# Masking row maxima by an added product, padding a contraction to 128 rows, and reordering GpSimd's work in a two-layer transformer block

## The edit

In M2 the diagonal unit gets a product over one row, a column of ones (`near`) against a row `far` of -1e30 for the first 64 queries and 0 for the rest, added to its last 64 key columns; VectorE then reduces each unit in one operation. In F `kT`, `qa` and the four split tiles have 128 rows instead of 97, the last 31 set to zero once. GpSimd's order in F is another: the first chunk's `front` of a head goes ahead of the previous head's last store and `tail`, and the next head's `front` ahead of `tail` of the first chunk; VectorE's `convolved` waits for an earlier output in addition.

```diff
@@ stage_max
+        far = st.sb("far", [1, P], BF16)
+        near = st.sb("near", [1, 64], BF16)
...
+                                    diagonal = causal and k0 + c + w == (t + 1) * P
                                     mm = nc.tensor.matmul(ps[slot][:, c:c + w], qb[:, k, t * P:(t + 1) * P],
-                                                          kb[:, k, k0 + c:k0 + c + w], start=True, stop=True)
+                                                          kb[:, k, k0 + c:k0 + c + w], start=True, stop=not diagonal,
+                                                          skip_group_check=True)
+                                    if diagonal:
+
+                                        mm = nc.tensor.matmul(ps[slot][:, c + w - 64:c + w], far[:], near[:], start=False,
+                                                              stop=True, skip_group_check=True)
...
+                nc.vector.memset(near[:], 1.0)
+                nc.vector.memset(far[:, 0:64], -1e30)
+                nc.vector.memset(far[:, 64:P], 0.0)
...
-                                if causal and k0 + kw == (t + 1) * P:
-
-                                    nc.vector.reduce_max(mx[0:64, at, piece], ps[slot][0:64, 0:kw - 64], AX_X)
-                                    nc.vector.reduce_max(mx[64:P, at, piece], ps[slot][64:P, 0:kw], AX_X).then_inc(m_done, 1)
-                                else:
-                                    nc.vector.reduce_max(mx[:, at, piece], ps[slot][:, 0:kw], AX_X).then_inc(m_done, 1)
+                                nc.vector.reduce_max(mx[:, at, piece], ps[slot][:, 0:kw], AX_X).then_inc(m_done, 1)
@@ stage_attention2_mlstm
-        kT = st.sb("kT", [QD + 1, S])
-        qa = st.sb("qa", [QD + 1, S])
+        kT = st.sb("kT", [P, S])
+        qa = st.sb("qa", [P, S])
         va = st.sb("va", [P, NT, VD + 1])
-        kh, kl, qh, ql = (st.sb(name, [QD + 1, 2, S], F32R) for name in ("kh", "kl", "qh", "ql"))
+        kh, kl, qh, ql = (st.sb(name, [P, 2, S], F32R) for name in ("kh", "kl", "qh", "ql"))
...
-                def head(h, k, last=False):
+                def head(h, k, first=False, last=False):
                     front(2 * h + 1)
+                    if not first:
+                        store(h - 1, 3)
+                        tail(2 * h - 1, 1)
                     store(h, 0)
                     if not last:
                         low(h + 1, 1 - k)
                     store(h, 1)
-                    tail(2 * h, 0)
                     if not last:
                         front(2 * h + 2)
+                    tail(2 * h, 0)
                     store(h, 2)
-                    store(h, 3)
-                    tail(2 * h + 1, 1)
...
+                store(MH - 1, 3)
+                tail(NT - 1, 1)
...
+                nc.vector.memset(qa[QD:P], 0.0)
+                nc.vector.memset(kT[QD:P], 0.0).then_inc(zeroed, 1)
+                dve.wait_ge(zeroed, 1)
                 nc.vector.memset(kT[QD:QD + 1], 1.0).then_inc(set_done, 1)
...
                 def convolved(n, a):
                     dve.wait_ge(xe_ready, n + 1)
+                    if not (isinstance(n, int) and n < 2):
+                        dve.wait_ge(o_ready, n - 1)
                     nc.vector.tensor_tensor(xc[:, a], cx[:], xe[:], ALU.mult).then_inc(xc_ready, 1)
```

More of the change, by code:

```diff
@@ L835, in _ @@
                 pe.sem_inc(b_free, 2)
+                pe.wait_ge(filled, 1)
                 with pe.Fori(0, heads // 2) as i:
@@ L2000, in stage_attention2_mlstm @@
         set_done = st.sem("set_done")
+        zeroed = st.sem("zeroed")
         c_loaded = st.sem("c_loaded")
@@ L2172, in _ @@
                 chain.at(3)
-                head(0, 0)
-                chain.at(15)
+                head(0, 0, first=True)
+                chain.at(12)
                 head(1, 1)
                 with pool.Fori(1, MH // 2 - 1) as i:
-                    chain.at(24 * i + 3)
+                    chain.at(24 * i)
                     head(2 * i, 0)
@@ L2180, in _ @@
                     assert chain.n == 24
-                chain.at(12 * (MH - 2) + 3)
+                chain.at(12 * (MH - 2))
                 head(MH - 2, 0)
                 head(MH - 1, 1, last=True)
+                store(MH - 1, 3)
+                tail(NT - 1, 1)
                 for k in range(2):
```

## The program it belongs to

```python
s = (jnp.einsum('bhqd,bkhd->bhqk', qn, k_nope)
     + jnp.einsum('bhqr,bkr->bhqk', qr, k_rope)).astype(jnp.float32) * scale
q_chunk = (blk * QBLK + jnp.arange(QBLK)) // CHUNK
mask = k_chunk[None, :] <= q_chunk[:, None]
s = jnp.where(mask, s, -1e30)
pr = jax.nn.softmax(s, axis=-1).astype(v.dtype)
return jnp.einsum('bhqk,bkhv->bhqv', pr, v)
...
xc = jax.nn.silu(_causal_conv(x_m, conv_w[i], conv_b[i]))
...
hm = _mlstm_chunkwise(mq, mk, mv, ig, fg).transpose(0, 2, 1, 3)
...
ml_out = ((hm.astype(x.dtype) + ml_skip[i] * xc) * jax.nn.silu(z)).astype(x.dtype)
```

## The kernel as it stood

| | |
|---|---|
| time, median of 3 runs | 4965.55 us (4960.58 to 4970.73) |
| profiled execution, its own time | 4966.59 us |
| its span, mean granted TensorE clock | 4964.7 us, 0.876 |
| TensorE busy | 4013.9 us (81%) |
| VectorE busy | 3062.4 us (62%) |
| ScalarE busy | 2189.0 us (44%) |
| GpSimd busy | 1210.5 us (24%) |
| stage M2, first to last product | 2409.3 to 2683.0 us |
| stage F, first to last of the low parts | 2791.1 to 3516.5 us |

### One profiled run, no edit

The page is one execution under the profiler, slowest core; times in us unless marked ns, Lnnn a source line. Parts: engine busy times, 40 slices in busy tenths (PEclk is TensorE's granted clock), DMA queues, the critical chain, the costliest instruction groups (busy, mean ns, idle before and its releaser), DMA issues. The chain is left out here.

```text
span 4964.7 us, 58560 instructions
## 1 busy us (share of the span) xinstructions
PE 4013.9 (81%) x18471; PEld 2955.9 (60%) x18471; DVE 3062.4 (62%) x4270; ACT 2189.0 (44%) x3845; POOL 1210.5 (24%) x1040
## 2 busy tenths in 40 slices
PE   6999787799997959977454587888797399999588
PEld 5887343466665848864101466666586277777466
DVE  4655888666665331113698477777434399999455
ACT  2221000688886222224100355555321178888455
POOL 0000300000000100000000356455100378888010
PEclk9999898899998979988555699889896599999799
DMA  3121411111002531124310332231352199999432
GB/s 121 59 70 50 131 46 30 39 25 24 23 22 85 169 131 61 61 64 113 94 36 2 95 78 65 64 74 52 108 177 90 58 401 415 414 413 414 147 126 94
DMA packets 245623, 588.37 MB, mean 119 GB/s; under 512 B 65267, under 2 KB 126777, under 8 KB 216941
## 3 DMA queue, kind: packets, MB, share of 16 engines
q1 hardware_dynamic: 194521, 312.42, 19.8%
q0 software_dynamic: 50976, 274.36, 14.8%
HBM read 460.27 MB, written 131.67 MB: 119 GB/s over the span
## 5 line engine op out<-in xcount | busy, mean ns | idle before, releaser
L1016 DVE TENSOR_TENSOR C_el<-C_e,C_eh 128x512 fp32r<-128x512 f32 (+1 forms) x544 | 373.7, 692 | 225.6 <-ACT C_eh L1048 224.3
L2284 DVE TENSOR_TENSOR F_el<-F_e,F_eh 128x512 fp32r<-128x512 f32 (+1 forms) x320 | 341.0, 1075 | 127.6 <-ACT F_eh L2423 120.7
L1047 ACT ACTIVATE C_e<-C_psS 128x512 f32<-128x512 f32 (+1 forms) x544 | 325.9, 599 | 118.7 <-PE C_psS L1067 82.9
L3157 DVE TENSOR_TENSOR X_wl<-X_w,X_wh 128x1024 fp32r<-128x1024 f32 x252 | 291.2, 1218 | 66.2 <-ACT X_wh L3092 66.2
L1048 ACT ACTIVATE C_eh<-C_psS 128x512 fp32r<-128x512 f32 (+1 forms) x544 | 321.0, 590 | 0.0
L656 DVE TENSOR_REDUCE B_mx<-B_ps 128x1 f32<-128x1024 f32 x256 | 296.3, 1217 | 21.2 <-PE B_ps L746 20.2
L2422 ACT ACTIVATE F_e<-F_psS 128x512 f32<-128x512 f32 (+1 forms) x320 | 172.9, 540 | 222.6 <-PE F_psS L2542 199.7
L337 PE MATMUL A_psG<-A_wh,A_uh 128*128 128x512 f32 (+1 forms) x656 | 252.0, 384 | 22.5 <-DVE A_late L447 8.1
L846 PE MATMUL M_ps<-M_kb,M_qb 96*128 96x512 bf16 (+2 forms) x320 | 147.2, 555 | 149.2 <-DVE M_mx L872 78.7
L3092 ACT CAST X_wh<-X_w 128x1024 fp32r<-128x1024 f32 x252 | 245.9, 1053 | 23.3 <-DMA X_w<-in_w_up_e,X_ix 23.0
L1066 PE MATMUL C_psS<-C_qs,C_kh 128*128 128x512 f32 (+1 forms) x544 | 219.0, 402 | 40.9 <-DVE C_qs L995 40.9
(11 more groups left out here) (512 smaller groups left out, 10795.5 us busy)
## 6 DMA issues: line engine op xcount, KB each, us to landing
y<-X_y SPq DMA_DIRECT2D x63, 512.0 KB, 8.0
F_xs<-xm SPq DMA_DIRECT2D x64, 256.0 KB, 3.4
A_late<-in_w_in SPq DMA_DIRECT2D x8, 1152.0 KB, 5.2
A_x<-in_x SPq DMA_DIRECT2D x16, 512.0 KB, 4.6
gates<-A_late SPq DMA_DIRECT2D x16, 512.0 KB, 2.7
C_qq<-hT POOLq DMA_DIRECT2D x32, 256.0 KB, 4.5
O_mixed<-attn SPq DMA_DIRECT2D x32, 256.0 KB, 3.9
O_gt<-gates SPq DMA_DIRECT2D x16, 512.0 KB, 4.7
```

What stands on the lines that cost most here:

```text
L1016: nc.vector.tensor_tensor(el[0:rows, slot], e[0:rows, slot], eh[0:rows, slot], ALU.subtract).then_inc(el_done, 1)
L1047: nc.scalar.activation(e[0:rows, slot], psS[slot][0:rows], ACT.Exp)
L2284: nc.vector.tensor_tensor(el[:, slot, 0:width], e[:, slot, 0:width], eh[:, slot, 0:width], ALU.subtract).then_inc(el_done, 1)
L3157: nc.vector.tensor_tensor(wl[:, k, q, cols], w[:, b, q, cols], wh[:, k, q, cols], ALU.subtract).then_inc(gul_v, 1)
```

## Timing with the edit

Faster: a run takes 1.1% less time than it did.

The kernel with the change takes 4910.33 us (median of 4 runs, 4904.19 to 4915.56) against 4963.07 us for the kernel before (4 runs, 4956.50 to 4970.73): a ratio of 0.9893, 95% interval 0.9872 to 0.9913, or 53 us less.

A forecast was written before the change was run, and what follows sets the result against it. VectorE was taken to set the pace in the maxima stage, and TensorE mostly to wait for low parts in the merged stage. -65 - 10 + 4 = -71 us, a few more for a faster clock: 4892 us, range 4865 to 4922.

The forecast's parts named there:

- One reduction over the full width costs what the second half costs now, so that 87 us of VectorE's work go: Maxima stage: one full-width diagonal reduction replaces two halves in series; 86.9 us of VectorE's reductions go, 176 us stay.
- Not all of that is won, since a fill can start only when its slot is free: Maxima stage: a 1,024-column fill, 1.03 to 1.15 us with handover, starts only after its slot's last reduction.
- A pair of units costs 1.15 + 1.25 us, tiles 0 to 7 of a head 7 us, the stage 211 us: Maxima stage: tiles 8 to 15 cost 19 us a head; eight heads make 211 us instead of 276, 65 us less.
- The denser products may lift the clock: Maxima stage: at the upper clock level the fill hides and the gain is up to 85 us.
- The padding leaves durations alone and costs 4 us of memsets: Merged stage: padding leaves columns and durations alone; two memsets before the loads add about 4 us.
- GpSimd's new order gives 10 us: Merged stage: convolution before output work removes most of ScalarE's 71.4 us of waits; TensorE feels part, 10 us gained.
- The way to a slower kernel: Merged stage: later output work and the convolved product's wait hold VectorE 80 us, giving about 4980 us; slower, chance 0.02.

## Looking back

### Why the prediction was right, and where it was not

The main cause of the 53 us is the maxima stage, in which VectorE set the pace and now reduces each diagonal unit in one operation of 128 rows instead of two of 64. With that stage's part of the change alone the kernel took 4910.9 us against 4963.4 us, the same as with the whole change, and in both traces the stage took 217.8 or 217.9 us instead of 276.4 us. The padding and the new order in the merged stage (exact attention and recurrent branch) are each measurable and cancel. The forecast of 4892 us, with 4865 to 4922 as its range, held the measured 4910 us; it named the right stage and cause, and asked 18 us too much.

Point by point:

- **One reduction over the full width costs what the second half costs now, so that 87 us of VectorE's work go.** Right. The durations of the reductions add up to 175 us instead of 263 us. A 128-row reduction of 1,024 columns takes 1.22 us, and a 64-row one took 1.23 us.
- **Not all of that is won, since a fill can start only when its slot is free.** Right: 88 us of reductions went and the stage got 59 us shorter. Two runs show where the other 29 us stayed. Without the mask product the stage took 212.6 us, so that product explains 5 us of them. With three slots of 1,024 columns in place of two of 1,536 the stage took 169.9 us, with the same products at the same clock.
- **A pair of units costs 1.15 + 1.25 us, tiles 0 to 7 of a head 7 us, the stage 211 us.** Mis-sized by 7 us (the terms themselves make 210 us). The timeline has 2.47 us for a pair, as a refill took 1.19 us to the next reduction, and hence 19.8 us for tiles 8 to 15; a head takes 27.2 us, which leaves 7.4 us for the rest. The gain is 58.6 us instead of 65 us.
- **The denser products may lift the clock** (up to 85 us instead of 65, and a few us of the forecast). They did not: 0.50 before and after, the lower level of 1.2 GHz, and still 0.50 with three slots, where the profile counts TensorE busy for 157.8 of 169.9 us. The Trainium skill, "TensorE: Matmul & The Clock Gate", section "What's actually happening", says that activity releases the gate. No trace of this stage shows a release. That is no proof against the sentence, since the ends of products are modelled in a profile and its busy time is not TensorE at its peak.
- **The padding leaves durations alone and costs 4 us of memsets.** The memsets' price is right: 4 to 5 us with the padding alone. The step missed a larger effect of the other sign. With the padding alone the stretch between the first and the last low part took 706.6 us at a granted clock of 0.92, against 725.4 us at 0.89 before, and 716.2 to 728.5 us at 0.88 to 0.90 in the five traces with the merged stage as before. TensorE's busy time fell by as much as the stretch, from 619.3 to 600.1 us, and its waits did not get fewer (80.3 us for low parts against 80.9 us). The value products, whose rows were not touched, got shorter too, 402 ns against 415 ns in the mean. So the gain came through the clock, not through the shape of a product. The kernel was 0.16% faster for it (interval 0.04 to 0.28%), the memsets included.
- **GpSimd's new order gives 10 us.** Wrong in sign. The order alone made the kernel 0.23% slower (0.09 to 0.37%) and the stretch 736.7 us instead of 725.4 us. The reason given, ScalarE's wait for the convolution, did nearly vanish, from 49.0 to 5.6 us within the heads, and with it 16 us of TensorE's waits for ScalarE. What failed is the step from there to TensorE's time: its waits for VectorE's low parts grew by 14 us, and its idle time as a whole went from 106.1 to 107.2 us, so that nothing was won there. The loss stands in its busy time, 629.5 us instead of 619.3 us for the same products, at a granted clock of 0.88 instead of 0.89. What GpSimd does meanwhile is seen: it now stands before the next chunk's load (261 us of waits against 14), since the loads come no earlier, and then runs convolution, output and split in one block. That this block is what moved the waits and lengthened the products is likely, but no run shows it.
- **The way to a slower kernel**, VectorE held up 10 us a head by GpSimd's later output work and by its own new wait for it, is not what happened. The order costs about 1.4 us a head (11.3 us over eight), and no wait of VectorE for GpSimd's output stands in the trace. What holds VectorE is GpSimd's split of the next head: one VectorE operation for 10.7 to 12.4 us at each of the seven splits, before the change too. With the new order alone it caught the scaling of the recurrent state four times in seven (mean 3627 ns instead of 864), and a low part otherwise; with the whole change it caught that scaling once. VectorE's busy time in the stretch grew by 5.9 us with the order alone.

In sum: -58.6 us for the maxima, +5 for the memsets, -19 for the padding's clock, +11 for the order make about -61 us by the stretches of one trace each; the three timed ratios, -1.19%, -0.16% and +0.23%, make -1.12%, and the whole change measured -1.07%.

Part of the hit is luck. The order was forecast at -10 us and measured at +11 us; the padding's effect on the clock, 13 us the other way by the timed runs and the memsets' price and 19 us by the two stretches, was not forecast at all. Without it the time would have come out at 4923 to 4929 us, an estimate from these figures, just above the range's upper end of 4922 us.

The held operations can be told in numbers: a two-input subtraction of 0.69 us lasted 10.7 to 12.4 us while GpSimd's three subtractions of 4.5, 4.5 and 2.4 us ran. The Trainium skill, "SBUF — State Buffer", section "SBUF: two separate sides", says that VectorE operations with two SBUF inputs and GpSimd operations that read SBUF take a shared pair of ports as an exclusive lock, each for one whole instruction. The trace agrees as to the blocking; but here VectorE got no turn between three GpSimd instructions in a row, and the measurement decides.

What stays open: why the padding raised the granted clock of the merged stage, and whether the order lowers it. The first is seen in both traces with the padding (0.92 and 0.92) and in none of the six without it (0.88 to 0.90), but the same padding in the maxima stage left 0.50 as it was. The memsets without the padding were not tried, so that a shift in the stage's rhythm is not ruled out. The order's loss in the stretch rests on one trace, 8 us beyond the longest of the five with the stage as before, of which one was granted 0.88 as well; that the kernel is slower is shown by ten timed executions.

### What to carry to other kernels

When work is taken from the engine that sets the pace, look at once at what it hands back and when: with two buffers a refill starts only at the release, and where the other buffer's reduction is shorter than the refill the period becomes the buffer's own reduction plus its refill (1.22 + 1.19 us here). Count what another buffer would take before anything else; here the same PSUM space cut in three gave 48 us of a stage of 218 us. Moving a helper engine's work earlier does not pay by itself: here the wait that it was to remove went, others took its place, and the inputs were there no earlier. And when a stage gets shorter or longer, ask whether it was TensorE's idle time or its busy time: with the padding alone and with the order alone nearly all of the merged stage's difference was busy time, at another granted clock.

### What the runs showed of the hardware

- A stage can stay at the lower clock level with TensorE busy nearly throughout by the profile, in which the ends of products are modelled: 157.8 of 169.9 us at 0.50.
- Products padded with zero rows from 97 to 128 kept their median (393 against 395 ns), while their stage was granted 0.92 instead of 0.88 to 0.90 and took 706.6 us instead of 716.2 to 728.5 us. Padding 96 rows to 128 did nothing for a stage at 0.50.
- A reduction's time follows its columns and not its rows: the diagonal units took 86.9 + 97.4 = 184 us in two operations of 64 rows each, and take 175 - 78 = 97 us in one of 128 rows.
- One VectorE operation with two SBUF inputs waited out three GpSimd operations in a row: 11.50 us for 0.68 us of work.
- The same stage, unchanged, differed by 12 us between five traces (716.2 to 728.5 us), nearly all of it in TensorE's busy time (611.9 to 623.1 us at 0.88 to 0.90).
